# Attention tiles in pairs of heads, with weighted-value matmuls alternating between the lower and upper 64 output partitions

### What does this kernel compute?

```python
def causal_attention(q, k, v, positions, scale):        # first attention ("mla")
    ...
        s = jnp.einsum('bqhd,bkhd->bhqk', qi, k).astype(jnp.float32) * scale
        ...
        p = jax.nn.softmax(jnp.where(mask, s, NEG_INF), axis=-1).astype(v.dtype)
        return jnp.einsum('bhqk,bkhd->bqhd', p, v)

def diff_attention(...):                                 # second attention ("diff")
    ...
        sc = jnp.einsum('bqhmd,bkhmd->bhmqk', qi, k).astype(jnp.float32) * scale
        ...
        a = jax.nn.softmax(jnp.where(mask, sc, NEG_INF), axis=-1)
        p = (a[:, :, 0] - lam * a[:, :, 1]).astype(v.dtype)
        return jnp.einsum('bhqk,bkhd->bqhd', p, v)

def conformer_conv(u, dw, dw_b, ln_g, ln_b, pw, pw_b):   # its last product is "pw"
    ...
    h = jax.nn.silu(layernorm(h, ln_g, ln_b))
    return h @ pw + pw_b
```

### What was edited?

Tiles come in pairs of heads: step u of an attention is the tile of head 2 * (u // 8) + u % 2 and query block u // 2 % 4. One function, `weighted_pair`, makes the weighted values of both heads of a query block at every even step from 4 to 34: eight matmuls of 128 columns, in turn for partitions 0 to 63 (even head) and 64 to 127 (odd head). It replaces `weighted` and `weighted_tile`. Because `mla0` and `mla1` are now open over many steps, each use of an accumulator has a fixed place (`V_BANK`) and waits for the last use in that place. The product `pw1` moves from step 17 to 19 and after `mla1` in the order, and the query and key terms of head 3 are loaded in one go after 30 score products.

```diff
-           ("ln_mean", "dve"), ("mla0", "dve"), ("ln_var", "dve"), ("pw0", "dve"), ("pw1", "dve"),
-           ("mla1", "dve"), ("diff0", "act"), ("sub0", "dve"), ("diff1", "act"), ("sub1", "dve"),
+           ("ln_mean", "dve"), ("mla0", "dve"), ("ln_var", "dve"), ("pw0", "dve"), ("mla1", "dve"),
+           ("pw1", "dve"), ("diff0", "act"), ("sub0", "dve"), ("diff1", "act"), ("sub1", "dve"),
...
+V_BANK = {name: i % 2 for name, i in V_AT.items()}
+V_BANK.update({"vx1": 0, "vx2": 0, "vx3": 0, "ln_mean": 0, "mla0": 1, "ln_var": 0, "pw0": 0, "mla1": 1, "pw1": 0,
+               "diff0": 1, "sub0": 0, "diff1": 1, "sub1": 0})
...
+PAIR_ENDS = ("mla0", "mla1", "diff0", "diff1")
+
+
+def tile_at(u):
+
+    return 2 * (u // 8) + u % 2, u // 2 % 4, u % 2
...
-                        if u == 8:
-                            sp.wait_ge(s_full, 24)
-                        if u in (8, 9):
-                            load_terms(3, (u - 8,))
+                        if u == 10:
+                            sp.wait_ge(s_full, 30)
+                            load_terms(3)
...
-                        head, qb = u // 4, u % 4
+                        _, qb, place = tile_at(u)
                         act.wait_ge(t_full, u + 1)
-                        if head >= 2:
-                            head_used(head - 2)
-                        act.activation(pt[head % 2][:, :, qb * P:qb * P + P],
+                        if u >= 8:
+                            pair_used(u // 2 - 4)
+                        act.activation(pt[place][:, :, qb * P:qb * P + P],
                                        TR[u % 2].rearrange("p (k q) -> p k q", k=4), ACT.Copy).then_inc(t_free, 1)
...
-                        if first and i >= 2:
-                            before, owner = V_USES[i - 2]
+                        if first and V_BEFORE[name]:
+                            before, owner = V_USES[V_AT[V_BEFORE[name]]]
                             pe.wait_ge(v_dve if owner == "dve" else v_act, V_FREED[owner].index(before) + 1)
-                        return V[i % 2]
+                        return V[V_BANK[name]]
...
-                    def weighted(head, name, vals):
-
-                        h = head % 4
-                        pe.wait_ge(t_free, 4 * head + 4)
-                        ps = bank(name, first=(h % 2 == 0))
+                    def weighted_pair(n):
+
+                        qb, vals = n % 4, vm if n < 8 else vc
+                        pe.wait_ge(t_free, 2 * n + 2)
+                        ps = bank(PAIR_ENDS[n // 4], first=(qb == 0))
                         for kb in range(4):
-                            last = pe.matmul(ps[64 * (h % 2):64 * (h % 2) + 64, :], vals[:, kb, 64 * h:64 * h + 64],
-                                             pt[head % 2][:, kb, :], start=(kb == 0), stop=(kb == 3))
-                        last.then_inc(pv_done if h % 2 == 0 else v_full, 1)
...
+                            for place in range(2):
+                                h = 2 * (n // 4 % 2) + place
+                                last = pe.matmul(ps[64 * place:64 * place + 64, qb * P:qb * P + P],
+                                                 vals[:, kb, 64 * h:64 * h + 64],
+                                                 pt[place][:, kb, qb * P:qb * P + P], start=(kb == 0), stop=(kb == 3))
+                        last.then_inc(pv_done if qb < 3 else v_full, 1)
...
-                        if t == 17:
-
+                        if t in (17, 19):
+
+                            i = (t - 17) // 2
                             pe.wait_ge(silu, 2)
-                            for i in range(2):
-                                product(f"pw{i}", *[(sw[:, SW_PW + GW * k + P * i:SW_PW + GW * k + P * i + P],
-                                                     sqx[:, k, :]) for k in range(2)])
-                        if t in (9, 10, 17, 18):
-                            weighted({9: 0, 10: 1, 17: 2, 18: 3}[t], f"mla{t // 8 - 1}", vm)
+                            product(f"pw{i}", *[(sw[:, SW_PW + GW * k + P * i:SW_PW + GW * k + P * i + P],
+                                                 sqx[:, k, :]) for k in range(2)])
...
-                        if 19 <= t < 35:
-                            weighted_tile(t - 19)
+                        if t >= 4 and t % 2 == 0:
+                            weighted_pair(t // 2 - 2)
```

More of the change, by code:

```diff
@@ L86 @@
            ("pool1", "dve"), ("vx0", "act"), ("vx1", "act"), ("vx2", "act"), ("vx3", "act"),
-           ("ln_mean", "dve"), ("mla0", "dve"), ("ln_var", "dve"), ("pw0", "dve"), ("pw1", "dve"),
-           ("mla1", "dve"), ("diff0", "act"), ("sub0", "dve"), ("diff1", "act"), ("sub1", "dve"),
+           ("ln_mean", "dve"), ("mla0", "dve"), ("ln_var", "dve"), ("pw0", "dve"), ("mla1", "dve"),
+           ("pw1", "dve"), ("diff0", "act"), ("sub0", "dve"), ("diff1", "act"), ("sub1", "dve"),
            ("stat_xa", "dve")] +
           [(f"xo{i}", "dve") for i in range(8)] + [("stat_ffn", "dve")])
-Y_ORDER = {6: "pool0", 7: "pool1", 2: "mla0", 0: "pw0", 1: "pw1", 3: "mla1", 4: "diff0", 5: "diff1"}
+Y_ORDER = {6: "pool0", 7: "pool1", 2: "mla0", 0: "pw0", 3: "mla1", 1: "pw1", 4: "diff0", 5: "diff1"}
 Y_TILES = list(Y_ORDER)
@@ L95 @@
 V_AT = {name: i for i, (name, _) in enumerate(V_USES)}
+V_BANK = {name: i % 2 for name, i in V_AT.items()}
+V_BANK.update({"vx1": 0, "vx2": 0, "vx3": 0, "ln_mean": 0, "mla0": 1, "ln_var": 0, "pw0": 0, "mla1": 1, "pw1": 0,
+               "diff0": 1, "sub0": 0, "diff1": 1, "sub1": 0})
+V_BEFORE = {}
+for _name, _at in V_AT.items():
+    _same = [b for b in V_AT if V_BANK[b] == V_BANK[_name] and V_AT[b] < _at]
+    V_BEFORE[_name] = _same[-1] if _same else None
 V_FREED = {owner: [n for n, o in V_USES if o == owner] for owner in ("dve", "act")}
 NORMS = ("stat_mix", "stat_xa", "stat_ffn")
-HEAD_ENDS = {1: "mla0", 3: "mla1", 5: "diff0", 7: "diff1", 8: "xo1", 9: "xo3"}
+PAIR_ENDS = ("mla0", "mla1", "diff0", "diff1")
+def tile_at(u):
+    return 2 * (u // 8) + u % 2, u // 2 % 4, u % 2
 class Steps:
@@ L568, in _ @@
                             sp.wait_ge(s_seen, 16 + 2 * (u - 4) + 2)
-                        sp.dma_start(bias[:, u % 4, :], btab[u // 4, u % 4]).then_inc(bias_in[u % 4], 16)
+                        head, qb, _ = tile_at(u)
+                        sp.dma_start(bias[:, u % 4, :], btab[head, qb]).then_inc(bias_in[u % 4], 16)
                         if u == 3:
@@ L665, in v_wait @@
                         act.wait_ge(v_full, V_AT[name] + 1)
-                        return V[V_AT[name] % 2]
+                        return V[V_BANK[name]]
                     def v_freed(name):
@@ L743, in exp_map, with pair_used @@
                                        accum_out=sums[:, m:m + 1]).then_inc(e_done, 1)
-                    def head_used(head):
-                        if head % 2 == 0 and head < 8:
-                            act.wait_ge(pv_done, head // 2 + 1)
+                    def pair_used(n):
+                        if n % 4 < 3:
+                            act.wait_ge(pv_done, 3 * (n // 4) + n % 4 + 1)
                         else:
-                            act.wait_ge(v_full, V_AT[HEAD_ENDS[head]] + 1)
+                            act.wait_ge(v_full, V_AT[PAIR_ENDS[n // 4]] + 1)
                     def evict_pt(u):
-                        head, qb = u // 4, u % 4
+                        _, qb, place = tile_at(u)
                         act.wait_ge(t_full, u + 1)
-                        if head >= 2:
-                            head_used(head - 2)
-                        act.activation(pt[head % 2][:, :, qb * P:qb * P + P],
+                        if u >= 8:
+                            pair_used(u // 2 - 4)
+                        act.activation(pt[place][:, :, qb * P:qb * P + P],
                                        TR[u % 2].rearrange("p (k q) -> p k q", k=4), ACT.Copy).then_inc(t_free, 1)
@@ L803, in _ @@
                             act.activation(b_hi[:, 2 + i, :], v_wait(f"mla{i}"), ACT.Copy).then_inc(y_hi, 1)
-                        if t == 17:
-                            for i in range(2):
-                                act.activation(b_hi[:, i, :], v_wait(f"pw{i}"), ACT.Identity,
-                                               bias=v("pw_b", i)).then_inc(y_hi, 1)
+                        if t in (17, 19):
+                            i = (t - 17) // 2
+                            act.activation(b_hi[:, i, :], v_wait(f"pw{i}"), ACT.Identity,
+                                           bias=v("pw_b", i)).then_inc(y_hi, 1)
                         if t in (26, 34):
@@ L812, in _ @@
                                 act.wait_ge(y_lo, 1)
-                            act.activation(sqx[:, 1, :], V[V_AT[f"diff{i}"] % 2], ACT.Copy).then_inc(v_act, 1)
+                            act.activation(sqx[:, 1, :], V[V_BANK[f"diff{i}"]], ACT.Copy).then_inc(v_act, 1)
                         if t in (27, 35):
@@ L845, in _ @@
```

(20 more changed lines are left out.)

### What did one profiled run look like?

The page is one execution under the profiler, slowest core; times in us unless marked ns, Lnnn a source line. Parts: engine busy times, 40 slices in busy tenths (PEclk is TensorE's granted clock), DMA queues, the critical chain, the costliest instruction groups (busy, mean ns, idle before and its releaser), DMA issues. The chain is left out here.

```text
span 1748.7 us, 22087 instructions
## 1 busy us (share of the span) xinstructions
PE 1645.5 (94%) x7472; PEld 1284.5 (73%) x7472; DVE 1117.7 (64%) x1604; ACT 705.8 (40%) x1082; POOL 227.8 (13%) x212
## 2 busy tenths in 40 slices
PE   6889989999999999999988999999999999999996
PEld 4467686578767888888866768567867788888874
DVE  8967973775345764764775886475444675575576
ACT  3232445663334432432443344664243442342343
POOL 6410501112012000000020151111102000000002
PEclk8989999999999999999998999999999999999998
DMA  3143143322212332333224223331312232232323
GB/s 135 48 153 96 61 122 96 103 61 93 82 37 85 96 96 97 96 97 96 90 79 142 85 73 121 91 115 49 97 49 61 86 97 94 96 98 95 97 83 109
DMA packets 50048, 159.69 MB, mean 91 GB/s; under 512 B 6576, under 2 KB 6832, under 8 KB 49072
## 3 DMA queue, kind: packets, MB, share of 16 engines
q1 hardware_dynamic: 49968, 158.63, 29.4%
HBM read 144.97 MB, written 7.34 MB: 87 GB/s over the span
## 5 line engine op out<-in xcount | busy, mean ns | idle before, releaser
L661 ACT ACTIVATE wh<-raw 128x1024 fp32r<-128x1024 f32 x246 | 260.5, 1060 | 659.0 <-PE psum L1221 646.5
L1219 PE MATMUL psum<-a_hi,wh 128*128 128x512 f32 x1072 | 423.4, 395 | 7.9 <-DVE wl L913 7.3
L913 DVE TENSOR_TENSOR wl<-raw,wh 128x1024 fp32r<-128x1024 f32 x246 | 302.7, 1231 | 187.3 <-ACT wh L661 187.1
L1221 PE MATMUL psum<-a_hi,wl 128*128 128x512 f32 x1072 | 419.9, 392 | 0.0
L1220 PE MATMUL psum<-a_lo,wh 128*128 128x512 f32 x1072 | 419.9, 392 | 0.0
L1219 PEld LDWEIGHTS psum<-a_hi,wh 128*128 128x128 f32 x1072 | 203.0, 189 | 57.1 <-DVE wl L913 12.3
L1219 PE MATMUL psum<-b_hi,wh 128*128 128x512 f32 x608 | 239.6, 394 | 5.6 <-DVE wl L913 2.5
L1220 PE MATMUL psum<-b_lo,wh 128*128 128x512 f32 x608 | 236.8, 389 | 0.0
L1221 PE MATMUL psum<-b_hi,wl 128*128 128x512 f32 x608 | 236.6, 389 | 0.0
L1220 PEld LDWEIGHTS psum<-a_lo,wh 128*128 128x128 f32 x1072 | 203.1, 189 | 43.4 <-issue 1.4
L1221 PEld LDWEIGHTS psum<-a_hi,wl 128*128 128x128 f32 x1072 | 202.8, 189 | 42.7
(11 more groups left out here) (209 smaller groups left out, 2171.1 us busy)
## 6 DMA issues: line engine op xcount, KB each, us to landing
raw<-in_w_main SPq DMA_DIRECT2D x106, 512.0 KB, 3.5
raw<-in_w_up SPq DMA_DIRECT2D x88, 512.0 KB, 3.5
raw<-in_w_down SPq DMA_DIRECT2D x32, 512.0 KB, 3.5
bias<-bias_scratch SPq DMA_DIRECT2D x32, 256.0 KB, 2.9
terms<-qk SPq DMA_DIRECT2D x48, 128.0 KB, 2.4
raw<-in_w_last SPq DMA_DIRECT2D x16, 384.0 KB, 3.0
bias_scratch<-stage SPq DMA_DIRECT2D x64, 64.0 KB, 1.6
raw<-in_w_first SPq DMA_DIRECT2D x6, 512.0 KB, 3.5
```

Of the source, the lines that this page charges most:

```text
L661: act.activation(wh[:, b].rearrange("p k m -> p (k m)")[:, 0:width], raw[:, b, 0:width], ACT.Copy).then_inc(w_hi, 1)
L913: dve.tensor_tensor(wl[:, b].rearrange("p k m -> p (k m)"), raw[:, b, :], wh[:, b].rearrange("p k m -> p (k m)").bitcast(F32), ALU.subtrac ...
L1219: pe.matmul(out_ap, wh[:, b, k, :], his[:, k, :], start=(begin and i == 0), stop=False)
L1221: last = pe.matmul(out_ap, wl[:, b, k, :], his[:, k, :], start=False, stop=(end and i == len(tiles) - 1))
```

### How fast was the old version?

| what | value |
|---|---|
| time, median of 3 (lowest, highest) | 1745.17 us (1744.55, 1749.18) |
| span of the profiled execution | 1748.7 us |
| TensorE matmul busy | 1645.5 us (94%) |
| VectorE busy | 1117.7 us (64%) |
| ScalarE busy | 705.8 us (40%) |
| GpSimd busy | 227.8 us (13%) |

### What happened to the run time?

Run time stayed within half a per cent, down by 0.46%.

| what | before | after |
|---|---|---|
| time, median (lowest, highest) of 5 runs each | 1748.94 us (1744.55, 1749.56) | 1738.91 us (1737.26, 1741.88) |
| ratio after / before, 95% interval | | 0.9954 (0.9940 to 0.9968) |
| span of the profiled execution | 1748.7 us | 1739.2 us |
| TensorE matmul busy | 1645.5 us | 1626.3 us |

The kernel became faster by 0.46%, about 8 us. The ratio is that of the two means (1739.46 and 1747.48 us), so it is not quite that of the medians. The kernel before has five runs here, two more than those whose median was 1745.17 us.

What follows compares the result with a forecast made beforehand. The prediction took TensorE to lead in the first attention and VectorE's busy share to limit the second's step. Terms 6 + 2 + 1 - 1 = 8 us a layer, 16 us in all, less some overlap staying partial, gave 1732 us, between 1721 and 1750.

Steps and rivals of the forecast that it cites:

- likelier than not: Both attentions: matmuls for outputs 0 to 63 and 64 to 127 run side by side, 14.6 us less TensorE time a layer.
- about 6 us come back: First attention: TensorE leads there, so about 6 us a layer of its freed time shorten the end.
- the step can fall to about 2.3 us: Second attention: the step falls from 2.57 us, with VectorE busy 13.75 of 16 us; 2 to 3 us over the stage.
- Spreading the lumps fills some of it, about 1 us: First attention, where ScalarE is full and TensorE idles: spreading the lumps of weighted values fills about 1 us a layer.
- ln_mean must now wait for the copy of vx3, about 1 us: A cost: ln_mean waits for the copy of vx3 in the same step, about 1 us a layer.
- The strongest way to the other side: Neighbours run one after the other, 2 x 2.6 us added with the ln_mean wait, little filled: 1751 us; slower held at 0.13.

### Why was the prediction right about the cause and wrong about the size?

**The main cause of the gain is that matmuls for the lower and the upper 64 output partitions run side by side.** With both heads of a pair writing the same 64 partitions, four matmuls of one head and then four of the other, all else kept, the kernel took 1753.47 us, 1.0034 of the kernel before; with them in alternating halves 0.9954. The difference, 0.80% or 14 us, is what the overlap is worth, and a pair of 16 matmul records takes 1.02 us instead of 1.89 us. The prediction held this likelier than not without a row that showed it, and it was so. Behind it, the Trainium skill's page TensorEngine Tiling (Array Packing), section Key Properties, says that different tiles of the array can do weight loads and matmuls in parallel; by that rule two column tiles would be up to twice as fast, and the runs agree with 1.89 / 1.02 = 1.85.

**The sum was too large.** The forecast was 1732 us, 13 us under the 1745.17 us then known (0.75%); measured were 0.46%. It had put 6 us a layer on the first attention, 2 on the second, 1 on filled idle time and -1 on a new wait: 8 us a layer, where the traces of the two kernels show 4.1 and 5.0 us. The step that failed is that of the second attention.

- *First attention, "about 6 us come back":* busy time freed was 14.6 - 8.8 = 5.8 us in the first layer. From the scores of step 2 to those of step 20 the kernel became shorter by 4.8 us there and 5.7 us in the second layer, of which 1.0 us is a tile of the second attention that now comes behind that mark. So 3.8 and 4.7 us for this term, the filled idle time and the new waits together, which the prediction had at 6. Right in kind, too high. It is where most of the gain lies: with this attention alone on one half the kernel was 0.54% slower than the changed one, with both 0.80%.
- *Second attention, "the step can fall to about 2.3 us":* this is the step that failed. The step stayed at 2.64 us, and from the scores of step 20 to `sub1`, the last small product behind the stage, it became 0.7 us longer in each layer, or 0.3 us shorter without the tile that moved into it, where the prediction had 2 us shorter. It took VectorE's busy share, 13.75 of 16 us, as the only floor and let the step fall to it. (It also read 2.57 us as the step, the shorter of two kinds that alternate, and 16 steps of 0.27 us less would have been 4.3 us and not 2 to 3.) What sets the double step is a loop. It can be read off the changed kernel's timeline, here cut to the rows of the loop:

```profile
337.24 1.13 PE L1319 MATMUL psum<-diag,ering 128*128 128x128 f32 x8 [0.70 <-POOL diag L659]
338.30 1.09 PE L1331 MATMUL psum<-pt,vc 128*64 128x128 f32 x16
339.32 0.73 PE L1360 MATMUL psum<-terms 96*128 96x512 f32 x2
339.95 0.69 DVE L1043 CUSTOM_DVE_ANT_0 ering<-psum,bias 128x512 f32<-128x512 f32 x1 [0.44 <-PE psum L1360]
340.57 0.69 DVE L1043 CUSTOM_DVE_ANT_0 ering<-psum,bias 128x512 f32<-128x512 f32 x1
341.18 0.16 DVE L1066 RECIPROCAL rec<-sums 128x2 f32<-128x2 f32 x1
341.51 0.61 POOL L659 TENSOR_SCALAR diag<-cst,rec 128x128 f32<-128x128 f32 x1 [2.30 <-DVE rec L1066]
342.52 1.13 PE L1319 MATMUL psum<-diag,ering 128*128 128x128 f32 x8 [0.70 <-POOL diag L659]
```

  From start to start: transposition 1.06, pair 1.02, scores until VectorE begins 0.63, two row minima 1.23, reciprocal 0.33, diagonal matrix until the next transposition 1.01; together 5.28 us. VectorE idles 0.44 us in it and TensorE 0.70 us, and still nothing can go faster. The kernel before has the same loop, link for link as long, with one tile where the pair stands now:

```profile
345.72 1.13 PE L1306 MATMUL psum<-diag,ering 128*128 128x128 f32 x8
346.78 1.09 PE L1327 MATMUL psum<-pt,vc 128*64 128x128 f32 x8
347.80 0.73 PE L1357 MATMUL psum<-terms 96*128 96x512 f32 x2
348.43 0.69 DVE L1029 CUSTOM_DVE_ANT_0 ering<-psum,bias 128x512 f32<-128x512 f32 x1 [0.25 <-PE psum L1357]
...
349.66 0.16 DVE L1052 RECIPROCAL rec<-sums 128x2 f32<-128x2 f32 x1
349.99 0.60 POOL L645 TENSOR_SCALAR diag<-cst,rec 128x128 f32<-128x128 f32 x1 [2.10 <-DVE rec L1052]
351.00 1.13 PE L1306 MATMUL psum<-diag,ering 128*128 128x128 f32 x8
```

  There TensorE shows no wait ahead of the transposition at 351.00, and 16.00 of 16 us busy, so it looked like the one engine that leads; but the loop was already as long as TensorE's own work of two steps. Three kernels that differ here only in the pair's time bear it out: pairs of 1.02, 1.51 and 1.89 us gave double steps of 5.28, 5.77 and 6.15 us, one for one. Before, each step had one tile of 1.02 us in its loop; after, every second step has a pair of 1.02 us. The loop through the pair is as long as it was, and the other, shorter one waits for it. With the second attention put back to one tile a step, without overlap, the double step was again 5.28 us and the time 1741.76 us (0.9972, against 0.9954, intervals touching).
- *"Spreading the lumps fills some of it, about 1 us":* it did, where it was said, and the new order cost more elsewhere. The kernel with the new order and no overlap shows both. In its first attention, step 2 to step 20, TensorE stood idle for 6.73 and 6.07 us, before for 7.63 and 8.05 us: 0.9 and 2.0 us filled. But its second attention, from step 20 to `sub1`, took 47.97 and 49.61 us against 43.47 and 43.46 us, 1.0 us of it the moved tile: two whole tiles, 1.89 us, now stood in the loop of every second step (6.15 against 5.28 us). The whole kernel was 0.34% slower than before, 6 us. So the ledger of the whole change is -14 us for the overlap and +6 us for the order that it needs; the prediction had no term for the second.
- *"ln_mean must now wait for the copy of vx3, about 1 us":* right; the wait was 0.83 us in each layer.
- *Not in the sum at all:* the granted clock. Beside one fall near 258 us and one between 1070 and 1077 us, which the kernel before has too, in the changed kernel it fell to the lower level (1.2 of 2.4 GHz) at 326 us and again at 360 us in the first layer, and at 1138 us in the second (0.65 and 0.50 in the two stretches of 2 us from there). A transposition, the product `pw1` and the way to the next scores then took 3.80 us (326.52 to 330.32), and 2.29 us (329.66 to 331.95) in the kernel whose first attention had no overlap, at full clock: 1.5 us. Of the eight kernels traced, the four with alternating halves in the first attention all show a fall at this place in both layers (beginning at 323 to 326 us and at 1135 to 1138 us), and none of the four without. So the fall comes with the overlap. What of it slows the clock is not shown. In the 7 us ahead TensorE was busy for 5.19 us in the changed kernel and for 6.05 us at the same place in the one whose first attention had no overlap; but the kernel before kept the full clock behind 7 us with only 4.76 us busy and a wait of 1.90 us (315.60 to 322.60). The three falls cost 4.8 us at most, an estimate from the same pieces of work at full clock (3.80 against 2.29 us, 4.85 against 3.16, 4.21 against 2.65); how much of it reaches the end was not measured. Behind these rows, the Trainium skill's page TensorE: Matmul & The Clock Gate, Part 1, says that the clock gate is set by how busy the array has been recently; the rows agree in part, as the kernel before stayed at full clock behind the least busy 7 us of the three.
- *The strongest way to the other side, "neighbours run one after the other", at 1751 us:* built as such, with one half for both heads, it is 0.34% above the kernel before, 6 us, which is that price. The price is met by luck: it stood on 2.6 us more of TensorE time in each first attention, and the groups show 15.7 against 14.6 us, 1.1 us more; the loss is in the second attention.

### What carries over to other kernels?

Matmuls that write 64 output partitions should come in alternating halves of them: here, with 128 rows and 128 columns each, 16 records took 1.02 us in turns, 1.51 us in two groups of eight, 1.89 us on one half. What that frees counts where TensorE leads. Where engines feed each other in a loop, add up the loop from start to start, since the busy shares show it from neither side: the same loop of 5.28 us stood behind TensorE at 16.00 of 16 us in the kernel before, and behind 13.82 us for TensorE, 13.62 for VectorE and 14.25 for ScalarE in 16 us (343 to 359) after. Work that is sped up by half but put twice into every second step leaves such a loop as long as it was.

### What did the runs show of the hardware that was not expected?

- Order inside a pair matters by degrees. Grouped by half, eight records and then eight, the pair still took 1.51 us and not 1.89: the first record of the second group starts 0.49 us behind the pair's start, before the first group's eight, 0.11 us apart, have all started.
- A weight load record of 64 columns lasts 132 to 137 ns at full clock, on one half and in turns. In turns 16 of them took 0.85 us of busy time (before, 8 did), so the loads for the two halves overlap as well as the matmuls. The line of the loads of one pair in the changed kernel's timeline:

```profile
343.58 0.85 PEld L1331 LDWEIGHTS psum<-pt,vc 128*64 128x64 f32 x16
```

- The clock fell without any long idle time: the longest waits of TensorE in the 7.5 us ahead of 326.5 us were 0.66, 0.86 and 0.70 us. The kernel before waited 1.90 us at one stroke there (ahead of 322.60) and kept the full clock.
